# One of four channel tiles of a 31-tap depthwise convolution moves from VectorE to GpSimd

**Trace summary.** The page is one execution under the profiler, slowest core; times in us unless marked ns, Lnnn a source line. Parts: engine busy times, 40 slices in busy tenths (PEclk is TensorE's granted clock), DMA queues, the critical chain, the costliest instruction groups (busy, mean ns, idle before and its releaser), DMA issues.

```text
span 1738.9 us, 27369 instructions
## 1 busy us (share of the span) xinstructions
PE 1668.2 (96%) x11280; PEld 1486.8 (86%) x11280; DVE 1295.7 (75%) x1507; ACT 840.9 (48%) x965; POOL 11.3 (1%) x25
## 2 busy tenths in 40 slices
PE   4989999998889999999999999999999999999998
PEld 3957999987769999899999589999899997699997
DVE  4996889884947898678886757885778876585554
ACT  4505545464436555554445345444644455364443
POOL 2000000000000000000000000000000000000000
PEclk9989999999989999999999999999999999999999
DMA  6432588843314986479874337985498953256551
GB/s 208 146 97 73 205 322 297 288 141 108 97 49 146 340 299 230 151 251 311 304 257 141 111 92 245 311 281 184 132 325 306 318 159 112 73 162 201 175 186 49
DMA packets 230512, 342.81 MB, mean 197 GB/s; under 512 B 6970, under 2 KB 193824, under 8 KB 230432
## 3 DMA queue, kind: packets, MB, share of 16 engines
q1 hardware_dynamic: 228608, 339.50, 58.1%
q10 hardware_dynamic: 1152, 1.40, 0.3%
q0 software_dynamic: 672, 0.79, 0.2%
HBM read 340.62 MB, written 1.05 MB: 196 GB/s over the span
## 4 chain that ended last, share of the span: by engine, by line
PE 78%; DVE 13%; issue 4%; ACT 4%; DMA 1%; SPq 0%; DVEq 0%; ACTq 0%
PE PS L589 20%; PE PS L664 19%; PE PS L590 10%; PE PS L569 9%; PE PS L548 7%; PE PS L556 4%; DVE wl L1349 3%; DVE Z L1677 3%; PE PS L631 2%; PE PS L614 2%; PE PS L716 1%; DVE Z L1450 1%; DVE RS L1789 1%; DMA raw<-ev_w_in 1%; PE PS L597 1%
## 5 line engine op out<-in xcount | busy, mean ns | idle before, releaser
L1349 DVE TENSOR_TENSOR wl<-raw,wh 128x2048 fp32r<-128x2048 f32 (+2 forms) x257 | 572.3, 2231 | 155.0 <-ACT wh L958 152.9
L589 PE MATMUL PS<-HP,wh 128*128 128x512 f32 x1728 | 607.9, 396 | 0.0
L958 ACT ACTIVATE wh<-raw 128x2048 fp32r<-128x2048 f32 (+2 forms) x257 | 477.8, 1861 | 167.9 <-PE PS L664 119.8
L590 PE MATMUL PS<-HP,wl 128*128 128x256 f32 x1728 | 483.8, 280 | 0.0
L589 PEld LDWEIGHTS PS<-HP,wh 128*128 128x128 f32 x1728 | 324.2, 188 | 75.0 <-DVE wl L1349 0.3
L664 PE MATMUL PS<-FX,wh 128*128 128x256 f32 x1920 | 346.4, 282 | 2.5 <-DVE FX L1516 2.5
L590 PEld LDWEIGHTS PS<-HP,wl 128*128 128x128 f32 x1728 | 326.2, 189 | 0.0
L664 PEld LDWEIGHTS PS<-FX,wh 128*128 128x128 f32 x1920 | 296.3, 189 | 5.1 <-DVE wl L1349 2.7
L664 PE MATMUL PS<-FX,wl 128*128 128x256 f32 x960 | 270.6, 282 | 0.0
L569 PE MATMUL PS<-HP,wh 128*128 128x256 f32 x1160 | 216.0, 289 | 5.2 <-ACT HP L1003 2.7
L569 PEld LDWEIGHTS PS<-HP,wh 128*128 128x128 f32 x1160 | 184.1, 194 | 9.7 <-issue 9.3
(11 more groups left out here) (245 smaller groups left out, 1607.1 us busy)
## 6 DMA issues: line engine op xcount, KB each, us to landing
ada<-ada_w SPq DMA_DIRECT2D x144, 512.0 KB, 5.9
raw<-ffn_w_gate SPq DMA_DIRECT2D x66, 1024.0 KB, 5.4
raw<-ffn_w_up SPq DMA_DIRECT2D x66, 1024.0 KB, 5.4
raw<-ffn_w_down SPq DMA_DIRECT2D x66, 1024.0 KB, 5.1
raw<-od_w_in SPq DMA_DIRECT2D x13, 1024.0 KB, 5.3
raw<-ev_w_in SPq DMA_DIRECT2D x10, 1024.0 KB, 5.5
raw<-w_in SPq DMA_DIRECT2D x8, 1024.0 KB, 5.3
raw<-w_out SPq DMA_DIRECT2D x8, 1024.0 KB, 6.1
```

Of the source, the lines that this page charges most:

```text
L589: mm(pairs(bank(bk)), lhsT=lhs(0, k), rhs=HP[:, k], start=k == 0, stop=False, skip_group_check=True)
L590: last = mm(bank(bk, 0, S), lhsT=lhs(1, k), rhs=HH[:, k, :], start=False, stop=k == k_tiles - 1, skip_group_check=True)
L958: last = A_(dst(wh), src, ACT.Copy)
L1349: last = tt(dst(wl), src, dst(wh).bitcast(F32), ALU.subtract)
```

**Starting point.**

- time, median of 3: 1742.56 us (1742.42 to 1744.69)
- the profiled execution: its own time, and its span: 1740.67 us, 1738.9 us
- busy share: PE, DVE, ACT, POOL: 96%, 75%, 48%, 1%
- mean granted TensorE clock: 0.986
- 87 to 127 us: DVE busy 40.00 us of 40.00; granted clock: 0.91
- 127 to 140 us: granted clock: 0.77

**Task.**

```python
def causal_dwconv(x, w):      # x: (B,S,C), w: (K,C)
    ...                       # y[s,c] = sum_k w[k,c] * x[s-K+1+k, c]

def even_mixer(h, w_in, sc_conv_w, cf_conv_w, cf_conv_b, cf_ln_g, cf_ln_b, w_out):
    z = h @ w_in                                              # 256x1024 @ 1024x2560
    sc_b, sc_c, sc_x, cf_a, cf_g = jnp.split(z, [...], axis=-1)   # 512 columns each
    y_sc = sc_b * causal_dwconv(sc_c * sc_x, sc_conv_w)       # 3 taps
    u = cf_a * jax.nn.sigmoid(cf_g)
    u = causal_dwconv(u, cf_conv_w) + cf_conv_b               # 31 taps, 512 channels
    u = jax.nn.silu(layernorm(u, cf_ln_g, cf_ln_b))
    return jnp.concatenate([y_sc, u], axis=-1) @ w_out
```

**Change tried.** GpSimd computes the convolution of the channel tile 3: for each tap a product of the shifted input with the tap's weight, broadcast along the positions, into one of two buffers, and then a sum onto the result, each operation waiting for the one before. VectorE loops over three tiles instead of four. Two semaphores order GpSimd's products and sums, and one (`cf_in`) tells it that the input is there.

```diff
@@ block.gpsimd @@
+            U, V = cols(Z, EV["U"], 4, 30 + S)[:, 3, :], cols(Z, EV["V"], 4)[:, 3, :]
+            Y = WK[:, 1024:1280], WK[:, 1280:1536]
+            wide = lambda name, i: pc(name, i).to_broadcast([P, S])
+            pool.wait_ge(ev("par_out"), NPG)
+            pool.wait_ge(ev("cf_in"), 2)
+            for k in range(TAPS):
+                if k >= 2:
+                    pool.wait_ge(ev("cf_sum"), k - 1)
+                pool.tensor_tensor(Y[k % 2], U[:, k:k + S], wide("cfw", 4 * k + 3), ALU.mult).then_inc(ev("cf_tap"), 1)
+                pool.wait_ge(ev("cf_tap"), k + 1)
+                if k:
+                    pool.wait_ge(ev("cf_sum"), k)
+                last = pool.tensor_tensor(V, Y[k % 2], V if k else wide("cfb", 3), ALU.add)
+                last.then_inc(ev("cf_sum") if k < TAPS - 1 else ev("cf_conv"), 1)
@@ block.vector @@
-                own.mark(tt(U[:, 2 * i:2 * i + 2, 30:], pairs(g), pairs(Z[:, EV["A"] + 512 * i:][:, 0:512]), ALU.mult))
+                tt(U[:, 2 * i:2 * i + 2, 30:], pairs(g), pairs(Z[:, EV["A"] + 512 * i:][:, 0:512]),
+                   ALU.mult).then_inc(ev("cf_in"), 1)
             own.wait(own.n)
+            dve.wait_ge(ev("cf_in"), 2)
             marks, due = [], [n0 + 7 + i for i in range(6)]
             for k in range(TAPS):
-                for t in range(4):
+                for t in range(3):
                     w = pc("cfw", 4 * k + t)
                     if k == 0:
                         ins = ts(V[:, t, :], U[:, t, 0:S], w, pc("cfb", t), ALU.mult, ALU.add)
                     else:
-                        own.wait(marks[4 * (k - 1) + t])
+                        own.wait(marks[3 * (k - 1) + t])
                         ins = stt(V[:, t, :], U[:, t, k:k + S], w, V[:, t, :], ALU.mult, ALU.add)
```

**Predicted.** VectorE was taken to set the pace: 49.8 + 6.9 (short convolution) + 62 x 0.6 = 94 us after 64.8 puts the subtraction near 159 instead of 133.8 us, 25 us later; predicted 1767 us, range 1733 to 1784.

**Effect.** Slower: a run takes 0.83% more time than it did.

The changed kernel takes 1758.4 us (median of 4, 1754.33 to 1760.57) where the kernel before took 1743.24 us (median of 4, 1742.42 to 1744.69). The ratio is 1.0083 with a 95% interval of 1.0063 to 1.0103, so it is slower by 15.2 us. The profiled execution took 1758.11 us and its span is 1756.3 us.

The account below looks back on a forecast made before the run.

Parts of the forecast that it names:

- 31 steps less: VectorE's convolution: removing 31 steps of 0.396 us saves 12.3 us, so the stretch shrinks from 62.1 to 49.8 us.
- the undisturbed gain: Whole kernel if the engines do not disturb each other: at most 11 us faster, about 1732 us; faster had chance 0.25.
- That the engines would take turns: VectorE's convolution beside GpSimd's: both stream two SBUF operands, so they alternate and the kernel gets slower, chance 0.71.
- That the times of the two engines add: Convolution stretch: 62 GpSimd operations of 0.6 us add to VectorE's time, putting the subtraction near 159 us, 25 us later.
- That the delay comes through whole: After the convolution: the subtraction needs all four channel tiles and later stages have TensorE full, so all 25 us reach the end.

**Why the prediction was right.**

**The cause.** The change is slower because VectorE and GpSimd take turns: a VectorE multiply-add step of the 31-tap convolution, which reads two tensor operands from SBUF, takes 0.813 us instead of 0.396 us while GpSimd's products and sums, which read SBUF too, are running. VectorE sets the pace of the convolution, and needs 75.9 us for three tiles where it needed 62.1 us for four. With GpSimd's operations left out the same three tiles took 50.0 us (kernel 1728.6 us against 1758.4 us). With everything kept and VectorE's second operand moved to PSUM the steps were at 0.39 us and the kernel at 1731.3 us; with two operands in SBUF and only the write in PSUM the steps were slow again (9.84 us for twelve, 1753.8 us).

**What GpSimd's work takes from VectorE outweighs what it takes over.** The prediction said that 31 steps less save 12.3 us and shrink VectorE's convolution from 62.1 to 49.8 us; measured without GpSimd's operations it was 50.0 us. This step held. The prediction also put the undisturbed gain at 11 us at most, about 1732 us, because TensorE's filler matmuls would end near 118 us and the channel sums behind them 4.2 us later. That bound was about 1 us too tight: without GpSimd's operations the filler ended at 117.7 us, but the sums took 1.9 us (3.5 us in the kernel before, where the mean granted clock was 0.77 from 127 to 140 us; here it was 1.00), VectorE did not wait for them, and the subtraction of the mean came 12.0 us earlier (121.76 us against 133.78 us). With all work done and VectorE's running sums in PSUM the kernel took 1731.3 us.

**That the engines would take turns** was the step that carried the sign, and it held: one VectorE instruction for one GpSimd operation, both at 0.81 to 0.82 us from start to start. The Trainium skill (SBUF — State Buffer, "Who interferes with whom") says that a VectorE instruction with two SBUF inputs contends with a GpSimd instruction that reads SBUF, and not with one that only writes. The runs agree on both halves: twelve steps took 9.75 us beside products and sums, and the longest of 90 steps took 496 ns beside memsets.

**That the times of the two engines add** did not hold in full, and there the size was off. The prediction charged VectorE 0.6 us for each GpSimd operation, its estimated whole length, 37 us in all, and so came to a subtraction 25 us later. It came 15.0 us later. VectorE lost only 26.0 us over 62 operations, 0.42 us each. Run only after VectorE was done, a GpSimd operation takes 0.68 us from start to start (0.61 us a product, 0.72 us a sum). Part of an operation thus runs beside VectorE's step: a full sum of both would be 0.396 + 0.68 = 1.08 us a pair, and a pair took 0.82 us. The term was 11.2 us too large; VectorE's convolution began 1.2 us later than before, mostly by a weight tile that landed late, and the difference is the 10 us by which the delay was forecast too long. It was luck that the estimated 0.6 us lay under the measured 0.68 us: with that, adding whole lengths would have given 42 us and missed by 5 us more.

The Trainium skill (SBUF — State Buffer, "SBUF: two separate sides") says that the one that starts first holds the shared ports for its whole instruction. For the recorded length of GpSimd's operations the trace does not agree, as VectorE lost 0.42 us for each and not 0.61 us or more, and the measurement decides.

**That the delay comes through whole** held: the subtraction that waits for all four tiles came 15.0 us later (148.80 us against 133.78 us), and the kernel took 15.2 us more. GpSimd itself was not late. It was done at 123.4 us, 18.5 us before VectorE.

**What to carry to other kernels.**

Before work is moved from VectorE to GpSimd, count the SBUF operands of what VectorE does at that time. With two of them beside a GpSimd operation that reads, each such operation took 0.42 us from VectorE here, and two of them stood in for one step of 0.396 us. If VectorE's running sum can lie in PSUM, the same division of the work pays (1731.3 us against 1741.8 us before); there GpSimd was the engine that ended last (121.3 us against 115.7 us). The engine that receives the work being done in time proves nothing; GpSimd was done 18.5 us before VectorE, and still the kernel was slower. Look at the step time of the engine that keeps the rest.

**What was not expected of the hardware.**

A VectorE step with one operand in PSUM and one in SBUF was no slower than with both in SBUF and GpSimd idle: 4.70 us for twelve against 4.75 us.

A long VectorE instruction can hold a GpSimd operation up for nearly all of its length. VectorE's split of a weight tile takes 2.2 us. A GpSimd operation that met one took 2.66 us in the changed kernel, and up to 2.98 us with VectorE's running sums in PSUM, where its neighbours took 0.61 to 0.74 us. With the sums in PSUM the splits themselves lost nothing; in the changed kernel they lost 0.4 to 0.5 us. Why the split loses in one and not in the other was not tried.

A VectorE tensor_scalar from SBUF to SBUF, which has only one tensor operand, is held up too, so a count of two operands does not find every collision. With the running sums in PSUM four of them, in the 3-tap convolution, took 2.99 us while GpSimd still worked; they took 1.14 us in the kernel with GpSimd's operations left out.
